# Router with stationary weights, one chain of choices for both token tiles, and a gather of four banks at a time

**Trace summary.** How to read it: one execution, slowest core, us unless ns; L and a number is a source line. 1 busy time by engine, 2 the same in 40 slices (tenths; PEclk the granted TensorE clock), 3 DMA queues, 4 the chain that set the end, 5 groups by cost and what they waited for, 6 DMA issues and landing times.

```text
span 1965.2 us, 32818 instructions
## 1 busy us (share of the span) xinstructions
PE 1773.5 (90%) x12838; PEld 1366.5 (70%) x12838; DVE 949.5 (48%) x1741; ACT 757.8 (39%) x1399; POOL 100.9 (5%) x158
## 2 busy tenths in 40 slices
PE   6888779987799999899999899999998799989997
PEld 6775657776444444487778588788876686789997
DVE  4742543377622211427344655435535454568684
ACT  5331323453122111423564533323335334555454
POOL 0010000004000000100000200000002000010000
PEclk8998889997899999999999899999998899989999
DMA  5598546766288889722101123222321230135552
GB/s 222 174 238 304 173 174 226 262 209 182 108 330 317 332 314 344 271 78 77 39 1 44 54 92 101 86 97 86 103 87 58 86 108 1 48 123 185 182 181 77
DMA packets 84850, 303.43 MB, mean 154 GB/s; under 512 B 10144, under 2 KB 12192, under 8 KB 84576
## 3 DMA queue, kind: packets, MB, share of 16 engines
q1 hardware_dynamic: 80640, 290.49, 42.8%
q0 software_dynamic: 2736, 7.35, 1.6%
q10 hardware_dynamic: 1328, 3.55, 0.5%
HBM read 347.22 MB, written 3.15 MB: 178 GB/s over the span
## 4 chain that ended last, share of the span: by engine, by line
PE 75%; DMA 11%; DVE 8%; ACT 4%; issue 2%; SPq 0%; ACTq 0%; DVEq 0%
PE bank L888 47%; PE bank L833 17%; DMA ring<-wall 10%; PE bank L1351 3%; PE bank L912 2%; PE bank L1389 2%; PE bank L1364 2%; PE bank L1374 2%; DVE w_lo L2028 1%; ACT w_hi L1581 1%; DVE BIG L2640 1%; DMA con<-consts 1%; PE bank L1411 0%; ACT XC L1650 0%; ACT BIG L1642 0%
## 5 line engine op out<-in xcount | busy, mean ns | idle before, releaser
L888 PE MATMUL bank<-BIG_f32r,w_hi 128*128 128x256 f32 (+1 forms) x2208 | 552.6, 339 | 23.6 <-DVE BIG_f32r L2043 15.6
L2028 DVE TENSOR_TENSOR w_lo<-ring,w_hi 128x1024 fp32r<-128x1024 f32 x260 | 322.6, 1250 | 352.5 <-ACT w_hi L1581 351.2
L888 PEld LDWEIGHTS bank<-BIG_f32r,w_hi 128*128 128x128 f32 x2208 | 382.8, 192 | 73.5 <-issue 25.5
L888 PE MATMUL bank<-BIG_f32r,w_lo 128*128 128x256 f32 (+1 forms) x1136 | 387.6, 341 | 0.0
L1581 ACT ACTIVATE w_hi<-ring 128x1024 fp32r<-128x1024 f32 x260 | 271.5, 1053 | 246.5 <-PE bank L888 157.1
L888 PE MATMUL bank<-AR_f32r,w_hi 128*128 128x256 f32 (+1 forms) x1066 | 268.7, 331 | 16.7 <-issue 9.4
L888 PEld LDWEIGHTS bank<-BIG_f32r,w_lo 128*128 128x128 f32 x1136 | 217.2, 191 | 25.4 <-issue 0.2
L888 PEld LDWEIGHTS bank<-AR_f32r,w_hi 128*128 128x128 f32 x1066 | 186.1, 193 | 37.6 <-issue 9.9
L888 PE MATMUL bank<-AR_f32r,w_lo 128*128 128x256 f32 (+1 forms) x448 | 147.5, 329 | 0.0
L888 PE MATMUL bank<-lnst_f32r,w_hi 128*128 128x256 f32 x318 | 101.2, 318 | 36.6 <-DVE w_lo L2028 33.4
L888 PE MATMUL bank<-XC_f32r,w_lo 128*128 128x256 f32 x424 | 127.6, 301 | 0.0
(11 more groups left out here) (357 smaller groups left out, 2294.4 us busy)
## 6 DMA issues: line engine op xcount, KB each, us to landing
ring<-wall SPq DMA_DIRECT2D x546, 512.0 KB, 4.6
w_extra<-wall SPq DMA_DIRECT2D x96, 512.0 KB
BIG<-t_rows POOLq DMA_DIRECT2D x16, 128.0 KB, 13.4
AR<-na_rows POOLq DMA_DIRECT2D x32, 64.0 KB, 7.4
con<-consts ACTq DMA_DIRECT2D x1, 1810.0 KB, 12.0
na_rows<-rpb_pad POOLq DMA_DIRECT2D x1, 1792.0 KB, 32.5
XC<-xin ACTq DMA_DIRECT2D x1, 1024.0 KB, 6.4
XC<-ctxin POOLq DMA_DIRECT2D x1, 1024.0 KB, 6.4
```

The costliest lines, as they stand in the source:

```text
L888: ins = nc.tensor.matmul(o, l, r, start=start and n == 0, stop=stop and n == 2, **kw)
L2028: V.tensor_tensor(w_lo[:, i % SPLIT_RING, :], ring[:, t % RING, :], w_hi[:, i % SPLIT_RING, :].bitcast(F32), ALU.subtract).then_inc(w_spli ...
```

**Old kernel.**

| what | value |
|---|---|
| time, median of 3 runs | 1963.24 us (1962.75 to 1963.44) |
| profiled execution, its own time | 1966.96 us |
| its span, first to last instruction | 1965.2 us |
| mean granted TensorE clock | 0.952 |
| TensorE busy (matmul) | 1773.5 us, 90% of the span |
| VectorE busy | 949.5 us, 48% |
| ScalarE busy | 757.8 us, 39% |
| chain that ended last | PE 75%, DMA 11%, DVE 8%, ACT 4% |

**Reference program.**

```python
def _moe(x, wr_g, br_g, wr_e, br_e, w_gate, w_up, w_down):
    def one_seq(xs):
        lg = (xs @ wr_g).astype(f32) + br_g            # 4 groups
        pg = jax.nn.softmax(lg, axis=-1)
        ptop, gsel = lax.top_k(pg, 1)
        le = ((xs @ wr_e).astype(f32) + br_e).reshape(-1, MOE_GROUPS, MOE_PER_GROUP)
        le = jnp.take_along_axis(le, gsel[:, :, None], axis=1)[:, 0]
        lv, esel = lax.top_k(le, MOE_TOPK)             # 2 of 8 in the group
        we = jax.nn.softmax(lv, axis=-1) * ptop
        local = jnp.einsum('sk,ske->se', we, jax.nn.one_hot(esel, MOE_PER_GROUP, dtype=f32))
        gate = (jax.nn.one_hot(gsel[:, 0], MOE_GROUPS, dtype=f32)[:, :, None]
                * local[:, None, :]).reshape(-1, MOE_EXPERTS)
        hg = jnp.einsum('sd,edh->seh', xs, w_gate)
        hu = jnp.einsum('sd,edh->seh', xs, w_up)
        h = jax.nn.silu(hg) * hu * gate[..., None].astype(xs.dtype)
        return jnp.einsum('seh,ehd->sd', h, w_down)
    return lax.map(one_seq, x).astype(x.dtype)
```

**Patch.** The router's weights become the stationary operand and the 256 tokens move, one product per chunk, each as soon as that chunk of the layer norm is there. The result, logits on 36 partitions, is copied to SBUF and turned by two small products with the identity; the first bank of transposed tokens is filled between the two. VectorE makes the choices of both tiles in one chain, each operation over both tiles (or as two operations back to back where a scalar per token enters). The first position of a maximum is found by multiplying with a falling row of numbers (`rev`) and taking the maximum again, in place of a scan and a difference. The low parts of all four transposed banks are computed behind the choices, where those of the first tile stood between the two chains before. The gather opens four banks at a time and takes the first tile's products for all four before the second tile's; it waits for each tile's selection by itself. The two last exponentials, and the arithmetic of the gates, are also done for both tiles together.

```diff
--- before.py
+++ after.py
@@ -394,7 +394,10 @@
         iota = aM.take(512)
         ones_row = aM.take(512)
         later = aM.take(P)
-        lg = aM.take(2, 36)
+        lgT = aM.take(S)
+        lg_g = aM.take(2, 4)
+        lg_e = aM.take(2, 32)
+        rev = aM.take(32)
         rt = aM.take(2, 12, 32)
         r_pos = aM.take(2, 2, 32)
         r_cnt = aM.take(6, 32)
@@ -611,7 +614,7 @@
                 add(*[("out1", h) for h in range(4)])
         plan.append("EIGHT_BANKS")
         add(("mean", "a"), ("var", "a"), ("rs", "a"))
-        add(("rt", 0), ("rt", 1), *[("xt", t, half) for t in range(2) for half in range(2)], "pos",
+        add("rt", ("xt", 0, 0), "lg", *[("xt", t, half) for t in range(2) for half in range(2)][1:], "pos",
             *[("gx", k) for k in range(KC)])
         plan.append("MOE")
         add(("mean", "b"), ("var", "b"), ("rs", "b"))
@@ -1300,24 +1303,31 @@
                                       skip_group_check=True)
             norm_sums("a")
 
-            pe.wait_ge(sem("ln_out"), KC)
             router = p_("router").rearrange("p (k n) -> p k n", k=KC)
+            b = open_("rt")
+            for k in range(KC):
+                pe.wait_ge(sem("ln_out"), k + 1)
+                mm(b[0:36, 0:S], router[:, k, :], X1[:, k, :], k == 0, k == KC - 1, "rt" if k == KC - 1 else None)
+
+            def turned(t, half):
+
+                b = open_(("xt", t, half))
+                for c in range(4):
+                    transpose(b[:, c * P:(c + 1) * P], X1[:, 4 * half + c, t * P:(t + 1) * P], ident,
+                              ("xt", t, half) if c == 3 else None)
+
+            turned(0, 0)
+            b = open_("lg")
+            evacuated(pe, "rt")
             for t in range(2):
-                b = open_(("rt", t))
-                for k in range(KC):
-                    mm(b[:, 0:36], X1[:, k, t * P:(t + 1) * P], router[:, k, :], k == 0, k == KC - 1,
-                       ("rt", t) if k == KC - 1 else None)
-
-            for t in range(2):
-                for half in range(2):
-                    b = open_(("xt", t, half))
-                    for c in range(4):
-                        transpose(b[:, c * P:(c + 1) * P], X1[:, 4 * half + c, t * P:(t + 1) * P], ident,
-                                  ("xt", t, half) if c == 3 else None)
+                mm(b[:, 64 * t:64 * t + 36], lgT[0:36, t * P:(t + 1) * P], ident[0:36, 0:36], done="lg" if t else None)
+            turned(0, 1)
+            turned(1, 0)
+            turned(1, 1)
 
             picked = lambda t: rt[:, t, 1, :]
             b = open_("pos")
-            pe.wait_ge(sem("rt_picked"), 2)
+            pe.wait_ge(sem("rt_picked"), 1)
             mm(b[:, 0:32], later, picked(0))
             mm(b[:, 32:64], later, picked(1), True, False)
             mm(b[:, 32:64], c_("ones"), picked(0), False, True)
@@ -1326,11 +1336,16 @@
             for t in range(2):
                 for half in range(2):
                     evacuated(pe, ("xt", t, half))
-            pe.wait_ge(sem("sel_ready"), 2)
-            for k in range(KC):
-                b = open_(("gx", k))
-                for n, (t, part) in enumerate((t, part) for t in range(2) for part in (xt_hi, xt_lo)):
-                    mm(b, part[:, t, k * P:(k + 1) * P], sel[:, t, :], n == 0, n == 3, ("gx", k) if n == 3 else None)
+            for k0 in range(0, KC, 4):
+                bs = [open_(("gx", k0 + k)) for k in range(4)]
+                for t in range(2):
+                    if not k0:
+                        pe.wait_ge(sem("sel_ready"), t + 1)
+                    for k in range(4):
+                        for part in (xt_hi, xt_lo):
+                            last = t == 1 and part is xt_lo
+                            mm(bs[k], part[:, t, (k0 + k) * P:(k0 + k + 1) * P], sel[:, t, :], t == 0 and part is xt_hi, last,
+                               ("gx", k0 + k) if last else None)
 
             def moe_weights(n, q):
 
@@ -1869,11 +1884,12 @@
             for t in range(2):
                 for half in range(2):
                     tell(f(xt_hi[:, t, half * 512:(half + 1) * 512], bank(act, ("xt", t, half)), ACT.Copy), "xt_high")
-                act.wait_ge(sem("rt_neg"), t + 1)
-                tell(f(rt[:, t, 0, 0:4], lg[:, t, 0:4], ACT.Exp, bias=SV[:, 16 + t:17 + t],
+            act.wait_ge(sem("rt_neg"), 1)
+            for t in range(2):
+                tell(f(rt[:, t, 0, 0:4], lg_g[:, t, :], ACT.Exp, bias=SV[:, 16 + t:17 + t],
                        accum_out=SV[:, 20 + t:21 + t]), "rt_gexp")
-                act.wait_ge(sem("rt_diff"), t + 1)
-                tell(f(SV[:, 32 + t:33 + t], SV[:, 28 + t:29 + t], ACT.Exp), "rt_eexp")
+            act.wait_ge(sem("rt_diff"), 1)
+            tell(f(SV[:, 32:34], SV[:, 28:30], ACT.Exp), "rt_eexp")
             for k in range(0, KC, 2):
                 frees(f(Xs[:, k, 0:512], bank(act, ("gx", k)), ACT.Copy), ("gx", k))
             for n in range(MOE_BLOCKS):
@@ -2469,6 +2485,7 @@
             step(V.tensor_reduce(r_two[:, 2, 0:1], later, AX.X, ALU.add))
             step(V.tensor_scalar(later, iota[:, 0:P], r_two[:, 2, 0:1], None, ALU.is_gt))
             step(V.memset(Xs[:, :, 2 * S:], 0.0))
+            step(V.tensor_scalar(rev, iota[:, 0:32], -1.0, 64.0, ALU.mult, ALU.add))
             for m in range(KC):
                 ins = V.scalar_tensor_tensor(z[:, m, :], X1[:, m, :], ALPHA1,
                                              bank(dve, ("out1", m // 2))[:, (m % 2) * S:(m % 2 + 1) * S], ALU.mult, ALU.add)
@@ -2477,43 +2494,38 @@
             layer_norm("a")
 
 
-            def first_max(t, vals, m, eq, incl, oh, w):
-
-                step(V.tensor_scalar(eq, vals, m, None, ALU.is_equal))
-                step(V.tensor_tensor_scan(incl, c_("scan_ones")[:, 0:w], eq, 0.0, ALU.mult, ALU.max))
-                step(V.tensor_copy(oh[:, 0:1], incl[:, 0:1]))
-                step(V.tensor_tensor(oh[:, 1:w], incl[:, 1:w], incl[:, 0:w - 1], ALU.subtract))
-
+            def each(ap, n):
+                return ap.unsqueeze(2).broadcast_to([P, 2, n])
+
+            def first_max(vals, m, v, top, oh, w):
+
+                step(V.tensor_reduce(m, vals, AX.X, ALU.max))
+                for t in range(2):
+                    ins = V.scalar_tensor_tensor(v[:, t, :], vals[:, t, :], m[:, t:t + 1], rev[:, 0:w], ALU.is_equal, ALU.mult)
+                step(ins)
+                step(V.tensor_reduce(top, v, AX.X, ALU.max))
+                step(V.tensor_tensor(oh, v, each(top, w), ALU.is_equal))
+
+            frees(V.tensor_copy(lgT[0:36, :], bank(dve, "rt")[0:36, 0:S]), "rt")
+            b = bank(dve, "lg")[:, 0:P].rearrange("p (t n) -> p t n", t=2)
+            V.tensor_tensor(lg_g, b[:, :, 0:4], bc(p_("router_bias")[:, 0:4], 2), ALU.add)
+            frees(V.tensor_tensor(lg_e, b[:, :, 4:36], bc(p_("router_bias")[:, 4:36], 2), ALU.add), "lg")
+            evacuated(dve, "lg")
+            hot_g, less, v, oh1, oh2 = rt[:, :, 3, 0:4], r_cnt[:, 5, 0:8], rt[:, :, 6, :], rt[:, :, 8, :], rt[:, :, 9, :]
+            first_max(lg_g, SV[:, 18:20], rt[:, :, 2, 0:4], SV[:, 38:40], hot_g, 4)
+            step(V.tensor_scalar(SV[:, 16:18], SV[:, 18:20], -1.0, None, ALU.mult), "rt_neg")
+            step(V.tensor_scalar(less.rearrange("p (t g) -> p t g", t=2), hot_g, 1.0, -NEG, ALU.subtract, ALU.mult))
+            groups = lg_e.rearrange("p t (g n) -> p (t g) n", g=4)
+            step(V.tensor_tensor(groups, groups, less.unsqueeze(2).broadcast_to([P, 8, 8]), ALU.add))
+            first_max(lg_e, SV[:, 22:24], v, SV[:, 40:42], oh1, 32)
+            step(V.scalar_tensor_tensor(lg_e, oh1, 4 * NEG, lg_e, ALU.mult, ALU.add))
+            first_max(lg_e, SV[:, 24:26], v, SV[:, 42:44], oh2, 32)
+            step(V.tensor_tensor(rt[:, :, 1, :], oh1, oh2, ALU.add), "rt_picked")
+            step(V.tensor_tensor(SV[:, 28:30], SV[:, 24:26], SV[:, 22:24], ALU.subtract), "rt_diff")
             for t in range(2):
-                def sv(n):
-                    return SV[:, n + t:n + t + 1]
-
-                b = bank(dve, ("rt", t))
-                frees(V.tensor_tensor(lg[:, t, :], b[:, 0:36], p_("router_bias"), ALU.add), ("rt", t))
-                evacuated(dve, ("rt", t))
-                step(V.tensor_reduce(sv(18), lg[:, t, 0:4], AX.X, ALU.max))
-                step(V.tensor_scalar(sv(16), sv(18), -1.0, None, ALU.mult), "rt_neg")
-                R = [rt[:, t, n, :] for n in range(12)]
-                first_max(t, lg[:, t, 0:4], sv(18), R[1][:, 0:4], R[2][:, 0:4], R[3][:, 0:4], 4)
-                ohg = R[3][:, 0:4].unsqueeze(2).broadcast_to([P, 4, 8])
-
-                step(V.tensor_scalar(R[4][:, 0:4], R[3][:, 0:4], 1.0, -NEG, ALU.subtract, ALU.mult))
-                step(V.tensor_tensor(R[5].rearrange("p (a b) -> p a b", a=4),
-                                     lg[:, t, 4:36].rearrange("p (a b) -> p a b", a=4), ohg, ALU.mult))
```

(32 more changed lines are left out.)

**Forecast.** The stretch from layer norm to experts was taken as bound by latency: 3.9 to 6.4 us gained, about 0.5 and 0.2 us given back, so 3.2 to 5.7 us less. Forecast 1958.2 us, range 1956.2 to 1961.5.

**Effect.** Change in run time: -0.41%.

The changed kernel took 1953.46 us (median of 5 runs, 1952.27 to 1957.25), the kernel before 1963.24 us (5 runs, 1960.31 to 1964.20). The ratio is 0.9959, with a 95% interval of 0.9945 to 0.9973: faster by 5.3 to 10.8 us. A second comparison, with 12 runs against 35 on one chip, gave 0.9977 (0.9963 to 0.9991), 1.8 to 7.3 us.

What follows compares the result with a forecast made beforehand.

Steps and rivals of the forecast that it cites:

- That the stretch is bound by latency: Layer norm to experts: engines wait for each other in turn, so time saved there reaches the end; 3.2 to 5.7 us.
- The premise that the weights' transfers rest meanwhile: Between layer norm and experts: the weights' transfers rest, so what is saved there was expected to reach the end.
- The first choice's start: Router: products start near 471.3 us, end near 476.8 or 478.2; copy, transposing products and wait add 1.5 to 2.6 us.
- the prediction's likelier case: Router's products: the clock rises after about four us of work, so sixteen products end near 476.8 us.
- the low clock: Router's products: granted clock stays at 0.50, about 0.45 us per product, so sixteen end near 478.2 us.
- The one chain: VectorE's choices: about as many steps as one tile's had, at about 0.24 us: 5.3 us; choices end at 483.6 to 486.1.
- What was given back: Costs against the 3.9 to 6.4 us gained: low parts ahead of the counts about 0.5 us, extra row 0.2 us.
- the low parts behind the chain: Between choices and counts: all four, at 0.65 us each, 2.6 us and more against 2.5 us; about 0.5 us given back.
- The extra row ahead of the norm: Ahead of the layer norm: one more row, costing 0.2 us.
- The gather: Ahead of the experts: its 1.3 us earlier start gains nothing, as VectorE is busy nearly throughout and its copies end the stretch.
- The sum: Whole stretch: 3.2 to 5.7 us less, more likely with the clock risen, giving 1958.2 us.
- the way from the products to the choices: Router: copy, four transposing products behind the first eight transposes and the wait for them, 1.5 to 2.6 us.

**Why the direction was right and the forecast size too small.**

The main cause: the two chains of choices on VectorE, one tile after the other, became one chain over both tiles, and the router's products, begun beside the norm, delivered both tiles' logits for it at once, 8.1 us after the norm's last step began; the old products delivered the first tile's at 7.75 us and the second tile's at 11.2 us. From the start of the norm's last step to the count of the choices the kernel before needed 21.71 and 21.73 us in two profiles, the changed one 15.64 and 16.05 us. The stretch behind it did not change (15.47 us from the count to the last copy before, 15.45 after), and the first expert block came 5.7 to 6.1 us earlier. Both parts are needed. The one chain with the old products brought the count 3.0 us earlier, the new products with the old two chains 0.3 us later, and the one chain with the new products begun only after the norm 2.2 us earlier.

**That the stretch is bound by latency and that its saving reaches the end.** Right within what the times can tell. The stretch gained 5.7 to 6.1 us and the extra row ahead of it cost 0.2 us; the 5.5 to 5.9 us left are a ratio of 0.9970 to 0.9972, and both comparisons of times hold it (0.9945 to 0.9973 and 0.9963 to 0.9991). Two other comparisons fit less well. With about 6 us of small VectorE operations put in, the stretch had its old length, and the ratio was 0.9986 (0.9971 to 1.0000), where 1.000 or a little more would fit. With only the gather's order put back, the first expert block still came 5.6 us earlier, but the ratio was 0.9990 (0.9975 to 1.0005), where 0.9972 would fit. So the 5.7 to 6.1 us are shown up to the first expert block; that they reach the end one for one agrees with the times of the two kernels and is not shown by itself.

The premise that the weights' transfers rest meanwhile was wrong for the start of the stretch: the DMA engines were busy for a 0.86 share between 475 and 482 us of the old profile. From 484 to 512 us the share was 0.01 or less, and in the changed kernel it was 0.01 or less from 480 to 512 us. The weights' transfers were issued again 8.7 us after the first expert block in both (at 522.6 us after 513.9, and at 514.5 after 505.8), so an earlier first block came with earlier transfers.

**The first choice's start.** The prediction let the products end near 476.8 us of the old span if the clock rose on the way, 6.0 us after the norm's last step began, or 7.4 us if it did not. They ended at 6.9 us in the first profile of the changed kernel (469.53 plus 6.12) and 7.3 us in the second. The granted clock was 0.50 for the first ten of them, 1.2 GHz, and rose to 1.00 during the last ones, later than the prediction's likelier case had it; in the second profile, where they ended at 480.9 us, it was still 0.54 between 478.0 and 480.5 us. (For the low clock, sixteen products at the 0.45 us that the prediction took end at 478.5 us and not at its 478.2; the ones at 0.50 took 0.43 us each.) The copy, the turning products and the wait for them then took 1.24 us, where 1.5 to 2.6 were forecast: the prediction put eight transposes ahead of the turning products, and the kernel has four, which took 0.66 us. The page TensorE: Matmul & The Clock Gate of the Trainium skill says in its section on what is actually happening that the point at which the clock rises differs between runs of the same kernel; the trace agrees, with 6.12 and 6.52 us for the same sixteen instructions. The first choice began at 8.1 and 8.5 us, where it had been 7.75 us: on this step alone nothing is won, and with the products changed alone the kernel measured 0.9998 (0.9977 to 1.0019).

**The one chain.** 5.3 us were forecast, 4.9 us measured (476.89 to 481.8), against 11.5 us for the two chains with the low parts of the first tile between them. An operation over both tiles, 64 elements, took 0.22 us, one over 32 elements 0.19 us: its cost hardly depends on the width. The page VectorE: DVE Perf Modes of the Trainium skill says in its section on the TRN2 errata that an operation which reads SBUF is slowed by a fixed cost per instruction and not by a factor; the trace agrees, with those 0.22 against 0.19 us.

**What was given back.** Over-priced: the low parts behind the chain were priced at 0.5 us more on the way from the last choice to the count: 2.6 us passed after, 2.5 us before, so it was 0.1 us, as they run while TensorE makes the prefix sums. The extra row ahead of the norm took 0.18 us, as forecast.

**The gather.** Right: no gain. With its old order put back, the distance from the count to the last copy stayed at 15.46 us, since VectorE's table work fills it; it had been 15.45 us.

**The sum.** 3.2 to 5.7 us were forecast, 5.0 us as the likeliest; less the row ahead of it, the stretch gave 5.5 to 5.9 us. The terms that were mis-sized are the low parts, the chain (0.4 us too dear each) and the way from the products to the choices (0.3 us or more); the products, which ended later than in the likelier case, took back up to 1.3 us of that.

**The step that failed: the rest of the program was taken to repeat itself.** The measured 1953.46 us lies 2.7 us below the low end of the range, 1956.2 us, and the measured 9.8 us are nearly twice the forecast 5.0 us. The range, 1.7 to 7.0 us of gain, was the doubt about the stretch (3.2 to 5.7 us) with 1.5 and 1.3 us added, and the prediction has no term for anything outside the stretch. The 5.9 us of the stretch alone would have given 1957.3 us, inside the range; it was the further 3.9 us, which no term named, that took the time out of it. No run ties these 3.9 us to the change, and a second comparison, of 12 runs of the changed kernel against 35, gave 5.1 us between the medians.

The rest does not repeat itself. The kernel before spread from 1950.5 to 1970.6 us over 35 runs on one chip. In two profiles of it the norm's last step began at 470.8 and 463.2 us, with no edit between them, and the experts' stage, during which the DMA engines were busy for 88% of the time, took 294.9 and 297.6 us. In the first pair of profiles 2.0 us ahead of the router and 3.8 us in the experts' stage fell in the change's favour, and 2.2 us behind it against. In a second pair the changed kernel reached the norm's last step 10.5 us later than the kernel before did, and its span was 3.8 us longer, while the stretch was again 5.7 us shorter and its median time 5 us lower.

The part ahead of the stretch goes with the granted clock there, whatever the kernel. Over 20 to 440 us of the span it was 0.93 or 0.94 in the four profiles in which the norm's last step began at 461.8 to 463.9 us, 0.93 and 0.92 at 467.2 and 468.8, 0.91 in the three at 470.8 to 472.4, and 0.90 at 473.7. The windows of the unchanged kernel's two profiles, with the granted clock third from the end (0.91 and 0.93):

```profile
20.00:440.00 420.00, 358.34 (x3393) 293.74 (x3392) 208.11 (x360) 159.62 (x279) 10.01 (x18) 0.91 0.64 216
```

```profile
20.00:440.00 420.00, 357.99 (x3448) 294.56 (x3447) 214.03 (x368) 163.21 (x283) 10.04 (x18) 0.93 0.65 219
```

**What stays open.** Experts' stages were 288.3 to 293.2 us in six profiles of kernels with one chain and 292.9 to 297.6 us in four with two. The stage's instructions are the same in all of them. Addresses alone do not do it (ratio 1.0002). With the one chain in place but its gain wasted the stage was 288.3 us, the shortest, and the time 0.9986 of the kernel before. So the changed program may carry a small gain of its own there. But from the first expert block to the end of the span the six took 1447.3 to 1453.5 us and the four 1450.7 to 1454.6 us, which overlap, and the second comparison of the two kernels (0.9977) gave less than the stretch alone. Ten profiles with this scatter do not settle it.

**What to carry to other kernels.**

Where small dependent operations on VectorE run once per tile, put the tiles into one chain, and see to it that the inputs of all tiles are there when it starts: the one chain alone gave 3.0 us and idled 3.2 us for the second tile's logits, the new products alone lost 0.3 us, and together they gave 5.7 to 6.1 us. Price a stretch from the last common event ahead of it to the first one behind it, where two executions agree within some tenths of a microsecond, and take the range for the end time from the scatter of the whole program. In a stretch that one engine fills, a better order on another engine brings nothing: 15.46 us with the old order of the gather, 15.45 with the new.

**What the runs showed of the hardware.**

The gather that ends earlier leaves TensorE idle for longer. In the changed kernel it waited 2.9 us ahead of the experts, with the old gather put back 1.9 us; and in the changed kernel the granted clock fell in the third expert block. Windows of the changed kernel and, behind it, of the one with the old gather (us; busy of PE, PEld, DVE, ACT and POOL; granted clock; DMA share; GB/s):

```profile
515.80:519.10 3.30, 3.30 (x23) 1.25 (x20) 0.00 (x0) 0.60 (x1) 0.40 (x1) 0.52 0.39 98
```

```profile
519.40:522.70 3.30, 3.30 (x37) 2.04 (x30) 0.00 (x0) 0.61 (x2) 0.40 (x1) 1.00 0.36 99
```

Work at the same place behind the start of the third block ran at 1.2 GHz in the one and at 2.4 GHz in the other, 23 matrix instructions against 37. ScalarE's copy of the third block came 12.4 us after that of the first, and 11.2 us with the old gather. The same fall was in all three profiles with the new gather and no operations added ahead of the choices (12.4, 12.0 and 11.9 us), and in none of the others (11.2 us in all seven). Their idle times ahead of the experts were 2.9, 2.7 and 2.7 us; with the new gather and the added operations it was 2.45 us, and the clock did not fall. That the longer idle time causes it is argued, not shown; whether the 1.2 us reach the end can't be read from times with this scatter.
